# The last modulation set in two halves, its row work on ScalarE, and five of its weight pieces on TensorE instead of twelve

## The diff under test

The last set of four tiles becomes two of two tiles. A piece of these holds two row blocks of `w_ada` with 2 x 256 columns each, loaded by two DMAs, and one half has 8 pieces; there are 64 pieces, as before. TensorE takes pieces 1, 6, 11, 22 and 38; VectorE takes the other 59. The operation that makes `norm_tmp` from `xT_raw` goes from VectorE to ScalarE. The sum of the fourth set stands ahead of unit 14 and that of the fifth ahead of unit 19. `xT_lo` is made one pair at a time, between later pieces. The small position loads are issued later. Loads and splits of units 18 and 19 move up by two places.

```diff
-ADA_SHARE = (1, 6, 11, 17, 22, 27, 33, 38, 43, 49, 54, 60)
+ADA_SHARE = (1, 6, 11, 22, 38)
...
-    SETS = QB
-    PER_SET = FIRST // SETS
+    SET_TILES = ((0, 4), (4, 4), (8, 4), (12, 2), (14, 2))
+    SET_START = (0, 16, 32, 48, 56, 64)
+    SETS = len(SET_TILES)
+    PIECES = SET_START[-1]
...
+    def first_sources_of(m):
+
+        e = set_of(m)
+        tile, count = SET_TILES[e]
+        each = 4 // count
+        k = (m - SET_START[e]) * each
+        rows = [w_ada[0][(k + r) * P:(k + r + 1) * P, 0:2 * D].rearrange("p (c n) -> p c n", c=2) for r in range(each)]
+        return [row[:, :, tile * P:(tile + count) * P] for row in rows]
...
+                if f == 0:
+                    act.wait_ge(scale_ready, SET_ORDER[j] + 1)
+                    if j >= 2:
+                        act.wait_ge(xlo_ready, j - 1)
+                    for k in range(2):
+                        col = 2 * j + k
+                        ins = nc.scalar.activation(norm_tmp[:, j % 2, k, :], xT_raw[:, col, :], ACT.Identity,
+                                                   scale=scale_col[:, col:col + 1], bias=modT[:, col:col + 1])
+                    ins.then_inc(xm_ready, 1)
...
-            for j in (2 * e, 2 * e + 1):
-                dve.wait_ge(staged, j + 1)
-                if j >= 2:
-                    dve.wait_ge(xlo_ready, j - 1)
-                for k in range(2):
-                    col = 2 * j + k
-                    ins = nc.vector.tensor_scalar(norm_tmp[:, j % 2, k, :], xT_raw[:, col, :], scale_col[:, col:col + 1],
-                                                  modT[:, col:col + 1], ALU.mult, ALU.add)
...
+                if e and at == 1:
+                    mod_first(e - 1)
                 if m in UNIT_SPLITS:
                     sub_units(UNIT_SPLITS.index(m) + 1)
-            norm_set(SETS - 1)
-            lo(0, UPB - 2)
-            lo(0, UPB - 1)
+                if e and at >= 2 and turned and SET_ORDER[turned[0]] < e:
+                    lo(0, turned.pop(0))
+            mod_first(SETS - 1)
+            lo(0, turned.pop(0))
...
+            SHARE_AT = {2: ADA_SHARE[3], 8: ADA_SHARE[4]}
+            SUM_AT = {4: 1, 10: 2, 14: 3, 19: 4}
...
-                if f == 0 and e + 1 < SETS:
-                    if i % 2 == 0:
-                        share_set(e + 1, i // 2)
-                    if i == PER_SET - 2:
-                        sum_first(e + 1)
+                if f == 0 and u in SHARE_AT:
+                    share(SHARE_AT[u])
+                if f == 0 and u in SUM_AT:
+                    sum_first(SUM_AT[u])
```

More of the change, by code:

```diff
@@ L251, in build @@
     ada_taken = sem("ada_taken")
+    part_summed = sem("part_summed")
+    part_ready = sem("part_ready")
     ada_summed = sem("ada_summed")
@@ L386, in build, with set_of @@
     FIRST_BANK = (0, 2, 6)
-    UNIT_LOADS = (13, 15, 16, 17, 25, 26, 27, 28, 34, 35, 37, 39, 44, 46, 48, 49, 53, 55, 60, 62)
-    UNIT_SPLITS = (None, 18, 19, 20, 26, 27, 29, 31, 36, 38, 40, 41, 45, 47, 52, 54, 56, 57, 61, 63)
+    UNIT_LOADS = (13, 15, 16, 17, 25, 26, 27, 28, 34, 35, 37, 39, 44, 46, 48, 49, 53, 55, 59, 60)
+    UNIT_SPLITS = (17, 18, 19, 20, 26, 27, 29, 31, 36, 38, 40, 41, 45, 47, 51, 52, 54, 56, 60, 61)
     W1_DONE = FIRST - 2
-    SETS = QB
-    PER_SET = FIRST // SETS
+    SET_TILES = ((0, 4), (4, 4), (8, 4), (12, 2), (14, 2))
+    SET_START = (0, 16, 32, 48, 56, 64)
+    SETS = len(SET_TILES)
+    PIECES = SET_START[-1]
+    SET_ORDER = [e for e, (tile, count) in enumerate(SET_TILES) for _ in range(count // 2)]
     LATE = 20
+    def set_of(m):
+        return max(e for e in range(SETS) if SET_START[e] <= m)
     BLOCK = 3 * UPB
@@ L448, in ada_slot @@
         if m.n0 < first:
-            return m.n0 % ADA_DEEP, m.n0 // ADA_DEEP + 1, None
-        deep = (first + ADA_DEEP - 1) // ADA_DEEP
+            return m.n0 % ADA_DEEP, landed_first(m.n0), None
+        deep = landed_first(PIECES - 1)
         if m.n0 < merge:
@@ L458, in ada_slot, with landed_first @@
         return slot, (m + -ffn2).count(each=ADA_RING, plus=before + 1), max(m.n0 + 1 - ADA_RING, ffn2)
[L460 to L464, removed]
+    def first_sources_of(m):
[5 more added lines that the diff above has]
+        return [row[:, :, tile * P:(tile + count) * P] for row in rows]
+    def landed_first(m):
+        return sum(4 // SET_TILES[set_of(i)][1] for i in range(m % ADA_DEEP, m + 1, ADA_DEEP))
     def ada_row(slot):
@@ L534, in load_first @@
                 sp.wait_ge(ada_used, ada_own(old + 1))
-            sp.dma_start(ada_row(slot).rearrange("p (c n) -> p c n", c=2), first_source(m)).then_inc(ada_in[slot], 16)
+            sources = first_sources_of(m)
+            for r, source in enumerate(sources):
+                size = ADA_COLS // len(sources)
+                dst = ada_row(slot)[:, r * size:(r + 1) * size].rearrange("p (c n) -> p c n", c=2)
+                sp.dma_start(dst, source).then_inc(ada_in[slot], 16)
         first_sources = ffn_sources(0, True, 0)
-        for m in range(SETS * KT):
+        for m in range(PIECES):
             load_first(m)
@@ L688, in _ @@
         rows(badas[0:16, 1, :], b_ada[0][P * P:].rearrange("(r n) -> r n", n=P))
[L689 to L698, removed]
         def cast_units(upto):
@@ L714, in cast, with small_loads, spread, a_exp_out @@
             nc.scalar.activation(w_hi[:, n.slot(SPLIT), 0:size], raw[:, n.slot(RAW), 0:size], ACT.Copy).then_inc(hi_ready, 1)
-        act.wait_ge(pos_in, 16 * 5)
-        nc.scalar.activation(a_exp[:], a_exp[:], ACT.Exp).then_inc(a_exp_ready, 1)
+        def small_loads():
+            def spread(dst, src):
+                act.dma_start(dst, src.rearrange("(o n) -> o n", o=1).broadcast_to((P, src.shape[0]))).then_inc(pos_in, 16)
+            spread(dt_bias[:], ssd_dt_bias[0])
+            spread(a_exp[:], ssd_a_log[0])
+            spread(skip[:], ssd_d[0])
+            spread(pos_row[:], positions[0])
+            act.dma_start(pos_col[:], positions[0].rearrange("(s p) -> p s", p=P),
+                          allow_slow_non_contiguous=True).then_inc(pos_in, 16)
+        def a_exp_out():
+            act.wait_ge(pos_in, 16 * 5)
+            nc.scalar.activation(a_exp[:], a_exp[:], ACT.Exp).then_inc(a_exp_ready, 1)
         def square(f, q):
@@ L769, in norm @@
         def norm(f):
-            FIRST_CASTS = {1: 8, 3: 14, 5: LATE}
+            FIRST_CASTS = {1: 8, 3: 14, 5: 18, 6: LATE}
             if f:
@@ L787, in norm @@
                     cast_units(FIRST_CASTS[j])
+                    if j == 1:
+                        small_loads()
+                    if j == 3:
+                        a_exp_out()
         def silu(o, bank=0):
@@ L1118, in ada_add @@
                 if e.n0 >= (2 if two else 1):
-                    dve.wait_ge(ada_summed, e.count(plus=-1 if two else 0))
+                    dve.wait_ge(ada_summed, e.count(plus=-1 if two and e.n0 > ADA_FIRST else 0))
                 nc.vector.tensor_scalar(acc[:], src, cact[:, 0:1], None, ALU.mult).then_inc(ada_used, 1)
@@ L1130, in mod_out, with set_summed, both @@
             nc.vector.tensor_tensor(modT[:, cols], psum[:, bank, 0:8 * sets], badaT[:, cols], ALU.add).then_inc(mod_ready, sets)
-        def mod_first(e):
[L1134 to L1139, removed]
+        def set_summed(e):
+            if e == SETS - 2:
+                dve.wait_ge(part_summed, 1)
+            else:
+                dve.wait_ge(ada_summed, min(e, SETS - 2) + 1)
+        def mod_first(e):
+            tile, count = SET_TILES[e]
+            def both(t):
+                return t[:, 0:2 * KT].rearrange("p (c k) -> p c k", c=2)[:, :, tile:tile + count]
+            set_summed(e)
+            ready = part_ready if e == SETS - 2 else mod_ready
+            nc.vector.tensor_tensor(both(modT), psum[:, 4 + e % 2, 0:2 * count].rearrange("p (c k) -> p c k", c=2),
+                                    both(badaT), ALU.add).then_inc(ready, 1)
+            if e == SETS - 2:
+                dve.wait_ge(part_ready, 1)
+            else:
+                dve.wait_ge(mod_ready, min(e, SETS - 2) + 1)
+            part = slice(tile, tile + count)
+            nc.vector.scalar_tensor_tensor(out=scale_col[:, part], in0=modT[:, mod_cols(1)][:, part], scalar=1.0,
+                                           in1=vecT[:, KT:2 * KT][:, part], op0=ALU.add, op1=ALU.mult).then_inc(scale_ready, 1)
         dve.wait_ge(c_turned, 1)
@@ L1170, in ada_first @@
         def ada_first(m):
-            e, k = divmod(m, KT)
-            acc, slot = ada_acc[e % 2], m % ADA_DEEP
-            dve.wait_ge(ada_in[slot], (m // ADA_DEEP + 1) * 16)
+            e = set_of(m)
+            each = 4 // SET_TILES[e][1]
+            k = (m - SET_START[e]) * each
+            acc, row = ada_acc[e % 2], ada_row(m % ADA_DEEP)
+            dve.wait_ge(ada_in[m % ADA_DEEP], landed_first(m) * 16)
             if k == 0:
@@ L1177, in ada_first @@
                     dve.wait_ge(ada_summed, e - 1)
```

(88 more changed lines are left out.)

## The program it belongs to

```python
c_act = jax.nn.silu(c)
mod = c_act @ w_ada[l] + b_ada[l]                     # c: 2048, w_ada: 2048 x 18432
sh1, sc1, g1, sh2, sc2, g2, sh3, sc3, g3 = jnp.split(mod, 9, axis=-1)
hn = _rms(h, norm_ffn1[l]) * (1 + sc1) + sh1          # h: 256 tokens x 2048
h = h + 0.5 * g1 * ((silu(hn @ w1) * (hn @ w3)) @ w2) # w1, w3: 2048 x 5632, w2: 5632 x 2048
```

## The kernel as it stood

| | before |
|---|---|
| time, median of 3 | 2654.57 us (2653.59 to 2656.27) |
| the profiled execution, its time | 2653.57 us |
| its span in the trace | 2651.8 us |
| TensorE matmul busy | 2564.9 us, 97% |
| VectorE busy | 1811.5 us, 68% |
| ScalarE busy | 1140.7 us, 43% |
| chain that ended last, share of TensorE | 89% |
| granted TensorE clock, mean | 0.981 |

### Profiler output for the unedited kernel

How to read it: one execution, slowest core, us unless ns; L and a number is a source line. 1 busy time by engine, 2 the same in 40 slices (tenths; PEclk the granted TensorE clock), 3 DMA queues, 4 the chain that set the end, 5 groups by cost and what they waited for, 6 DMA issues and landing times.

```text
span 2651.8 us, 35055 instructions
## 1 busy us (share of the span) xinstructions
PE 2564.9 (97%) x12706; PEld 2172.9 (82%) x12706; DVE 1811.5 (68%) x2076; ACT 1140.7 (43%) x1387; POOL 66.3 (3%) x67
## 2 busy tenths in 40 slices
PE   6899999999997999999999999999799999999998
PEld 5788888888886999898788888887688888888886
DVE  6887666666665877876876676766669555555555
ACT  3243434444444555544456443443544344444442
POOL 1000000000001100000000000000200000000000
PEclk9899999999998999999999999999899999999999
DMA  9998877777775777754454687887489666666664
GB/s 366 356 331 285 267 233 264 238 265 237 262 241 180 240 266 252 256 164 130 121 170 134 193 289 246 267 269 230 147 293 338 189 190 190 190 190 190 190 190 150
DMA packets 288170, 609.89 MB, mean 230 GB/s; under 512 B 23426, under 2 KB 24004, under 8 KB 287172
## 3 DMA queue, kind: packets, MB, share of 16 engines
q1 hardware_dynamic: 285840, 600.78, 69.9%
q10 hardware_dynamic: 1700, 4.58, 0.5%
q0 software_dynamic: 528, 3.17, 0.3%
HBM read 604.24 MB, written 4.22 MB: 229 GB/s over the span
## 4 chain that ended last, share of the span: by engine, by line
PE 89%; DVE 6%; DMA 2%; issue 1%; ACT 1%; POOL 0%; SPq 0%; DVEq 0%; ACTq 0%; POOLq 0%
PE psum L1753 25%; PE psum L1755 25%; PE psum L1754 25%; PE psum L1958 3%; PE psum L1959 3%; PE psum L1960 3%; PE psum L1981 3%; PE psum L1741 2%; DMA ada_more<-in_w_ada 2%; DVE w_lo L1096 1%; DVE ada_acc L1181 1%; PE psum L1760 1%; DVE y L1387 0%; DMA ada_raw<-in_w_ada 0%; DVE h L1390 0%
## 5 line engine op out<-in xcount | busy, mean ns | idle before, releaser
L1096 DVE TENSOR_TENSOR w_lo<-raw,w_hi 128x1024 fp32r<-128x1024 f32 x850 | 1037.4, 1223 | 605.3 <-ACT w_hi L714 603.1
L714 ACT ACTIVATE w_hi<-raw 128x1024 fp32r<-128x1024 f32 x850 | 898.1, 1060 | 1062.0 <-PE psum L1755 982.0
L1753 PE MATMUL psum<-w_hi,xT_hi 128*128 128x512 f32 x1984 | 791.0, 399 | 6.5 <-issue 3.8
L1755 PE MATMUL psum<-w_hi,xT_lo 128*128 128x512 f32 x1984 | 777.9, 392 | 0.0
L1754 PE MATMUL psum<-w_lo,xT_hi 128*128 128x512 f32 x1984 | 777.7, 392 | 0.0
L1753 PEld LDWEIGHTS psum<-w_hi,xT_hi 128*128 128x128 f32 x1984 | 376.3, 190 | 86.9 <-issue 8.1
L1755 PEld LDWEIGHTS psum<-w_hi,xT_lo 128*128 128x128 f32 x1984 | 375.6, 189 | 79.9
L1754 PEld LDWEIGHTS psum<-w_lo,xT_hi 128*128 128x128 f32 x1984 | 376.5, 190 | 76.4
L1753 PE MATMUL psum<-w_hi,aT_hi 128*128 128x512 f32 x704 | 277.0, 393 | 5.7 <-DVE aT_lo L1291 5.0
L1754 PE MATMUL psum<-w_lo,aT_hi 128*128 128x512 f32 x704 | 275.9, 392 | 0.0
L1755 PE MATMUL psum<-w_hi,aT_lo 128*128 128x512 f32 x704 | 275.9, 392 | 0.0
(11 more groups left out here) (233 smaller groups left out, 1911.1 us busy)
## 6 DMA issues: line engine op xcount, KB each, us to landing
raw<-in_ffn_w SPq DMA_DIRECT2D x528, 512.0 KB, 4.5
ada_raw<-in_w_ada SPq DMA_DIRECT2D x256, 512.0 KB, 5.7
raw<-in_w_in SPq DMA_DIRECT2D x224, 512.0 KB, 3.7
ada_more<-in_w_ada SPq DMA_DIRECT2D x32, 512.0 KB, 10.9
raw<-in_w_br_ssd SPq DMA_DIRECT2D x32, 512.0 KB, 5.4
raw<-in_w_br_att SPq DMA_DIRECT2D x32, 512.0 KB, 4.7
raw<-in_w_out SPq DMA_DIRECT2D x32, 512.0 KB, 5.1
h<-in_x SPq DMA_DIRECT2D x1, 2048.0 KB, 9.6
```

The lines of the kernel that those rows point to most:

```text
L714: nc.scalar.activation(w_hi[:, n.slot(SPLIT), 0:size], raw[:, n.slot(RAW), 0:size], ACT.Copy).then_inc(hi_ready, 1)
L1096: nc.vector.tensor_tensor(w_lo[:, n.slot(SPLIT), 0:size], raw[:, n.slot(RAW), 0:size], w_hi[:, n.slot(SPLIT), 0:size], ALU.subtract).then_ ...
L1753: nc.tensor.matmul(o, hi[:, kt + k, toks], whi, start=a, stop=False)
L1755: ins = nc.tensor.matmul(o, lo[:, kt + k, toks], whi, start=False, stop=b)
```

## Timing with the edit

About level: a run takes 0.3% less time than it did.

After the change the kernel takes 2647.35 us (median of 6 runs, 2644.31 to 2648.72), before 2654.35 us (6 runs, 2652.94 to 2656.27). The ratio is 0.997, 95% interval 0.996 to 0.998: 7.0 us faster. The profiled execution of after has a span of 2646.7 us, that of before 2651.8 us, so these two traces show 5.1 us of it.

What follows compares the result with a forecast made beforehand. DMA engines bound the kernel where the change acts, TensorE later. The first phase ends 8 to 9 us earlier, less 1 to 2 us for short rows and fewer units in hand: 2647.0 us, between 2643.0 and 2652.0 us.

Steps and rivals of the forecast that it cites:

- main term: First phase: three more units before the last sum, five behind it, so the phase ends 8 to 9 us earlier.
- the place of the forecast: The first phase, up to its end, forecast near 156.6 us before the change and near 148 us after.
- the load engines bound the first 120 us: Where the change acts, DMA engines bound the kernel: full at 387 GB/s from 60 to 80 us.
- the last piece would land near 127.9 us: Last piece of modulation weights: same bytes, so it should land at about the same time as before, near 127.9 us.
- Fewer units behind the last sum: End of first phase: five units (13.7 us) follow the last sum instead of eight.
- reach the last sum between 130 and 133 us: TensorE, first phase: fits three more units (8.2 us), loses seven pieces (17.8 us), reaches the last sum at 130 to 133 us.
- end the phase near 148 us: First phase: with 13.7 us of units behind the last sum, it ends near 148 us, 8 to 9 us earlier.
- the three units: TensorE must fit three more units, 8.2 us, in before the last sum of the first phase.
- about even: VectorE takes seven more pieces (9.0 us) and gives away 6.7 us, with idle time waiting for pieces.
- The 1 to 2 us taken off for short rows and short stock: Half sets load 1 KB rows by twice the DMAs; stages feeding TensorE behind 130 us start with fewer units: 1 to 2 us off.
- The slower case: Short DMA rows take a third longer over the last 16 pieces, last piece 7 us late: 2657 us; slower: 0.05.

## Afterwards

### Why the prediction was right in its number and wrong in its main term

The main cause of the 7.0 us is not one edit but two of about the same size. One is the halved last modulation set: with it put back whole the kernel took 2650.22 us instead of 2647.35 us, 2.9 us more (2.5 us with each kernel against the kernel before of its own session). The other the prediction never priced. In the second block of each FFN, far behind the place of the forecast, two one-column sums on TensorE were set apart. With that edit alone the kernel before took 3.9 us less (2651.15 for 2655.04 us), and taken back from the kernel after it cost 2.7 us (2650.01 for 2647.35 us; 2.0 us with each against its own kernel before). Which of the two is larger is not shown. The reason for the second is seen in the traces: behind 32 one-column matmul records in a row TensorE ran at 1.2 GHz for 3.4 us in three of four cases, at 1.5 to 1.6 us each, and behind 16 it did not.

What is left is small and not clear of the spread: the small loads moved late gave 1.6 us by one pair of medians (3.9 us without them, 5.5 us with them) and 0.6 us by another (2647.94 us with them put back early in the kernel after, 2647.35 us without), and the five pieces and the row work on ScalarE cost about 1.0 us (4.5 us gained with them and the last set whole, 5.5 us without either, small loads late and sums apart in both).

- The prediction held that the load engines bound the first 120 us and that the last piece would land near 127.9 us as before. Right as far as the windows tell: they moved 357 to 388 GB/s from 60 to 120 us, at a share of 1.00 to 1.09, and the last packet of these pieces ended at 127.3 us in the kernel after.
- Fewer units behind the last sum, eight before and five after: right as a mechanism.
- The prediction had TensorE reach the last sum between 130 and 133 us and end the phase near 148 us, 8 to 9 us earlier. This is the step that failed. TensorE ran the last sum at 136.9 us (before, at 129.2 us), then waited 1.6 us ahead of unit 20. Counted in its matmuls, it ended the phase at 154.2 us, where the kernel before had ended at 156.5 us: 2.3 us earlier. Over two traces of each code the phase ended 3.7 us earlier in the mean, and with the last set whole again the kernel lost 2.9 us.
- What stood in its place: the three units were fitted in ahead of the last sum, but late. The sum ahead of unit 14, which the prediction did not place, ran at 118.2 us. In the chain TensorE waits 6.3 us for the third set's sum and comes out of it at 1.2 GHz, unit 10 takes up to 107 us, ScalarE can cast unit 14 only then, VectorE waits 2.2 us for the cast, and four of the eight pieces of the half set stand behind that in VectorE's order. This is read from the chain and was not tried by a run of its own.
- It had VectorE come out about even, with idle time while it waits for pieces. That was wrong near the end: VectorE added the last piece at 134.1 us, 4.9 us later than before, so the last sum could not have run at 130 to 133 us even with TensorE free. With four pieces of the second and third set moved from VectorE to TensorE the sums came 0.5 to 0.8 us earlier and the time was the same, 2647.33 us, so its load in those sets is not the limit. Whether its load in the two half sets is, no run tried.
- The 1 to 2 us taken off for short rows and short stock: of the right sign, and not measured by itself. The window with rows of 1 KB moved 357 GB/s where that with rows of 2 KB moved 387, and the wait ahead of unit 20 was 1.6 us. The slower case that the prediction named needed the last pieces to take a third longer and to land 7 us late; they did not.
- The time forecast was 2647.0 us, 7.6 us under before, and 2647.35 us was measured. That is luck: the 2.0 to 3.9 us of the two sums, which the forecast did not count, took the place of some 4 us that the first phase did not give (7.6 us forecast, 3.7 us in the mean of the traces).

What stays open: why the fourth sum ran so late, beyond the reading of the chain; 0.9 us that after gained near 830 us, far from any edit; when 32 records bring the clock down and when not; and the split of what is left between small loads, pieces and row work.

### What to carry to other kernels

Read a diff for each edit's own place on the engine that bounds the kernel, and for every place that its code runs at: one that looks like tidying, such as setting two short sums two units apart, was worth as much as the one that gave the change its name, and it acted in both FFNs. Where a bounding engine waits in program order for another, and that one waits for a slot that the first must free, cutting the awaited work in half need not halve the wait (here the chain shows it, no run tried it): follow the chain round the loop, with the clock that TensorE has behind the wait, before counting what fits in. And when a gain is a quarter of a per cent, the forecast's number can come true by two errors; only taking the edits back one at a time told them apart.

### What the runs showed of the hardware

- 32 records of one-column matmuls in a row (3.6 us, no gap on TensorE) were followed by 3.4 us at 1.2 GHz in three of four cases, in the two profiled kernels that had them: near 256 and 2065 us with the two sums together in the kernel after, near 256 us in the kernel before, but not near 2070 us there. 16 records (1.84 us) at a time in the same places were not, in the six other kernels.
- A stretch of 3.4 us at 1.2 GHz where TensorE bounds the kernel cost 1.5 to 1.6 us.
- Loads with rows of 1 KB among them moved 357 GB/s at a DMA share of 1.09, where rows of 2 KB alone moved 387 GB/s at 1.05. In the first of these windows a packet of 1 KB took 51 ns and one of 2 KB 91 ns.
- Two executions of the same code stood 1.5 us apart behind the first 250 us. The later one had a granted clock of 0.85 over its first 140 us, the earlier one 0.88.
